# Six mixer weight units of a two-layer hybrid trunk: full-precision matmuls replaced by three rounded passes

**Trace summary.** One profiled execution on the slowest core, in us unless ns is written; L12 is line 12 of the kernel. 1 busy time (PEld: TensorE's weight loads), 2 busy tenths in 40 slices (PEclk: granted clock), 3 DMA queues, 4 the chain that ended last, 5 costly groups with the idle time before them and its releaser, 6 DMA issues.

```text
span 2035.8 us, 20432 instructions
## 1 busy us (share of the span) xinstructions
PE 1916.2 (94%) x8103; PEld 1373.6 (67%) x8103; DVE 1332.4 (65%) x1553; ACT 928.6 (46%) x1054; POOL 240.6 (12%) x225
## 2 busy tenths in 40 slices
PE   6999997998899999999989988999999999999996
PEld 5444856845588864457567456878788787878784
DVE  4597258421355537952663125988989898989895
ACT  4221144113344422301431144777777777777774
POOL 7470001101000046400020001000000000000010
PEclk7999998998899999999989988999999999999998
DMA  7333422026455244333310335999999999999992
GB/s 229 124 124 124 165 83 83 1 83 217 152 189 190 72 158 163 124 124 124 124 42 1 134 135 197 392 379 389 363 374 382 356 395 356 395 358 394 346 395 104
DMA packets 206446, 434.72 MB, mean 214 GB/s; under 512 B 8600, under 2 KB 47872, under 8 KB 206352
## 3 DMA queue, kind: packets, MB, share of 16 engines
q1 hardware_dynamic: 196464, 414.20, 56.2%
q0 software_dynamic: 5072, 16.90, 2.3%
q10 hardware_dynamic: 4816, 2.34, 0.4%
HBM read 422.93 MB, written 10.49 MB: 213 GB/s over the span
## 4 chain that ended last, share of the span: by engine, by line
PE 82%; DVE 11%; ACT 4%; issue 3%; DMA 1%; ACTq 1%; DVEq 0%; SPq 0%
PE bank L2012 22%; PE bank L2408 13%; PE bank L2410 13%; PE bank L2409 13%; PE bank L2005 6%; DVE split_e L1315 3%; PE bank L2211 1%; DVE phase L1525 1%; PE bank L2276 1%; ACT split_e L866 1%; PE bank L2278 1%; PE bank L2077 1%; PE bank L2270 1%; PE bank L2542 1%; DMA ring<-in_moe_w_up 1%
## 5 line engine op out<-in xcount | busy, mean ns | idle before, releaser
L1315 DVE TENSOR_TENSOR split_e<-ring,split_e 128x2048 fp32r<-128x2048 f32 x264 | 600.5, 2290 | 54.3 <-ACT split_e L866 54.3
L866 ACT ACTIVATE split_e<-ring 128x2048 fp32r<-128x2048 f32 x264 | 503.8, 1919 | 160.6 <-PE bank L2410 156.2
L2012 PE MATMUL bank<-ring,hT 128*128 128x512 f32 x768 | 336.5, 596 | 1.7 <-ACT hT L1105 1.7
L2408 PE MATMUL bank<-split_e,fx_e 128*128 128x512 f32 x704 | 278.7, 396 | 2.0 <-DVE fx_e L1866 2.0
L2410 PE MATMUL bank<-split_e,fx_e 128*128 128x512 f32 x704 | 274.7, 390 | 0.0
L2409 PE MATMUL bank<-split_e,fx_e 128*128 128x512 f32 x704 | 274.2, 389 | 0.0
L2012 PEld LDWEIGHTS bank<-ring,hT 128*128 128x128 f32 x768 | 144.2, 190 | 179.1 <-issue 176.9
L2408 PEld LDWEIGHTS bank<-split_e,fx_e 128*128 128x128 f32 x704 | 132.2, 188 | 28.2 <-DVE fx_e L1866 2.2
L2410 PEld LDWEIGHTS bank<-split_e,fx_e 128*128 128x128 f32 x704 | 132.2, 188 | 28.2
L2409 PEld LDWEIGHTS bank<-split_e,fx_e 128*128 128x128 f32 x704 | 132.3, 188 | 26.3
L2408 PE MATMUL bank<-split_e,f_actT_e 128*128 128x512 f32 x352 | 138.6, 394 | 9.5 <-DVE f_actT_e L1874 9.5
(11 more groups left out here) (453 smaller groups left out, 2722.2 us busy)
## 6 DMA issues: line engine op xcount, KB each, us to landing
ring<-in_moe_w_gate SPq DMA_DIRECT2D x40, 2048.0 KB, 11.5
ring<-in_moe_w_up SPq DMA_DIRECT2D x40, 2048.0 KB, 11.3
ring<-in_moe_w_down SPq DMA_DIRECT2D x40, 2048.0 KB, 11.6
ring<-in_w_in SPq DMA_DIRECT2D x28, 2048.0 KB, 7.9
ring<-in_ffn_w_gate SPq DMA_DIRECT2D x11, 1024.0 KB, 5.4
ring<-in_ffn_w_up SPq DMA_DIRECT2D x11, 1024.0 KB, 7.9
ring<-in_ffn_w_down SPq DMA_DIRECT2D x11, 1024.0 KB, 8.7
ring<-in_ssm_w_glu SPq DMA_DIRECT2D x8, 1024.0 KB, 6.2
```

Of the source, the lines that this page charges most:

```text
L866: nc.scalar.activation(split_e[j % NBUF][:, HI, :], ring[:, s * PIECE + i * HGRP:s * PIECE + (i + 1) * HGRP], ACT.Copy).then_inc(split_hi, 1)
L1315: V.tensor_tensor(split_e[j % NBUF][:, LO, :], ring[:, s * PIECE + i * HGRP:s * PIECE + (i + 1) * HGRP], split_e[j % NBUF][:, HI, :].bitca ...
L2012: last = mm(B[bank][:, :], src[:, k, t * P:(t + 1) * P], w[:, k, n0:n0 + 512], start=k == 0, stop=k == kt - 1)
L2408: mm(bank, a[HI], w[HI], start=first, stop=False)
```

**Starting point.**

| | before |
|---|---|
| median time | 2036.32 us |
| time of the profiled execution | 2037.58 us |
| its span | 2035.8 us |
| TensorE (PE) busy | 1916.2 us, 94% |
| VectorE (DVE) busy | 1332.4 us, 65% |
| ScalarE (ACT) busy | 928.6 us, 46% |
| mean DMA rate | 214 GB/s |
| share of the chain that ended last | PE 82%, DVE 11%, ACT 4% |
| line 2012 (`tokens_out`) in that chain | 22% of the span |

**Reference program.**

```python
for l in range(DEPTH):
    h = rms_norm(x, norm_mix[l])
    (q_m, k_m, v_m, u_s, q_g, k_g, v_g, a_g, b_g, z_g,
     gate_a, gate_b, gate_c) = split_columns(h @ w_in[l])
    ...
    y_a = moba_attention(q_m, k_m, v_m) @ w_up_moba[l]
    y_s = jax.nn.gelu(s5_ssm(u_s, ...))
    glu_a, glu_b = jnp.split(y_s @ ssm_w_glu[l], 2, axis=-1)
    y_b = glu_a * jax.nn.sigmoid(glu_b)
    ...
    y_c = o_g.reshape(b_, s_, GDN_WIDTH) @ w_up_gdn[l]
    merged = (jax.nn.sigmoid(gate_a) * y_a + jax.nn.sigmoid(gate_b) * y_b
              + jax.nn.sigmoid(gate_c) * y_c)
    x = x + merged @ w_out[l]
    x = x + cross_attention(...)
    x = x + (swiglu(...) if l % 2 == 0 else moe_swiglu(...))
return rms_norm(x, norm_final)
```

**Patch.** Each of the six units is split into 4 groups of 1024 columns, 24 groups per layer. ScalarE writes the high part of a group into a spare part of the ring (six places in turn), VectorE writes the rest in place over the group. The activations (`y`, the attention's output, the recurrence's output, `merged`) are also written as two parts: ScalarE (for `y`, VectorE) writes the high part from PSUM, and VectorE then subtracts it from the same bank for the rest. TensorE waits for the rests and makes three passes (`split_out`).

```diff
+            def split_out(l, j, bank, src, t, n0, width, first, last_pass, src_ready=None):
+                per_group = GRP // width
+                for k in range(4 * per_group):
+                    m = FIRST_SPLIT[j] + k // per_group
+                    if first and k % per_group == 0:
+                        pe.wait_ge(split_lo, unit_splits(l) + m + 1)
+                    if src_ready is not None:
+                        pe.wait_ge(x_lo, src_ready + k + 1)
+                    at = (k % per_group) * width + n0
+                    hi, lo = (v[:, at:at + 512] for v in (unit_hi(m), unit_lo(j, k // per_group)))
+                    a = [src[v][:, k, t * P:(t + 1) * P] for v in (HI, LO)]
+                    mm(B[bank][:, :], a[LO], hi, start=k == 0, stop=False)
+                    freed = mm(B[bank][:, :], a[HI], hi, start=False, stop=False)
+                    if last_pass and k % per_group == per_group - 1:
+                        freed.then_inc(split_used, 1)
+                    last = mm(B[bank][:, :], a[HI], lo, start=False, stop=k == 4 * per_group - 1)
+                return last
...
+            def unit_split_hi(l, j, groups):                      # ScalarE
+                for i in groups:
+                    m = FIRST_SPLIT[j] + i
+                    if i == 0:
+                        act.wait_ge(slot_full[j % NSLOT], slot_after_unit(l, j))
+                    if m >= 6:
+                        act.wait_ge(split_used, unit_splits(l) + m - 5)
+                    nc.scalar.activation(unit_hi(m), unit_raw(j, i), ACT.Copy).then_inc(split_hi, 1)
...
+            def unit_split_lo(l, j, groups):                      # VectorE
+                for i in groups:
+                    m = FIRST_SPLIT[j] + i
+                    dve.wait_ge(split_hi, unit_splits(l) + m + 1)
+                    V.tensor_tensor(unit_lo(j, i), unit_raw(j, i), unit_hi(m).bitcast(F32), ALU.subtract).then_inc(split_lo, 1)
```

Where ScalarE and VectorE do this:

```diff
                 for s in range(MH + 2):                            # ScalarE, block attention
...
                     if 2 <= s <= MH and s % 2 == 0:
                         glu_tanh(s // 2 - 1)
+                    if s == 4:
+                        unit_split_hi(l, U_GLU + 1, range(2, 4))
+                    if s in (5, 6):
+                        unit_split_hi(l, U_UPM, [s - 5])
+                    if s == 8:
+                        unit_split_hi(l, U_UPM, range(2, 4))
                     if 1 <= s <= MH:
                         moba_pT(s - 1)
...
                     moba_norm(h)                                   # VectorE, block attention
+                    if h == 3:
+                        unit_split_lo(l, U_GLU + 1, range(2, 4))
+                    if h == 5:
+                        unit_split_lo(l, U_UPM, range(2))
+                    if h == 7:
+                        unit_split_lo(l, U_UPM, range(2, 4))
                     if h % 2 == 1:
                         glu_branch(h // 2)
+                    if h >= 3 and h % 2 == 1:
+                        moba_lo((h - 3) // 2)
+                moba_lo(MH // 2 - 1)
...
                     nc.scalar.activation(o_tok[rows_, c // 2], ...).then_inc(o_evac, 1)
+                    unit_split_hi(l, U_UPG, [c])                   # ScalarE, recurrence, chunk c
...
+                    unit_split_lo(l, U_UPG, [c])                   # VectorE, recurrence, chunk c
 
                 dve.wait_ge(o_evac, NCHUNK * (l + 1))
...
                 last.then_inc(mg_ready, 1)                         # VectorE, merged is whole
+                unit_split_lo(l, U_OUT, range(2, 4))
+                for b in range(4):
+                    dve.wait_ge(x_hi, XS * l + X_MG + b + 1)
+                    V.tensor_tensor(merged_r[LO][:, 2 * b:2 * b + 2, :], B[4 + b][:, :].rearrange("p (c n) -> p c n", n=SEQ),
+                                    merged_r[HI][:, 2 * b:2 * b + 2, :].bitcast(F32), ALU.subtract).then_inc(x_lo, 1)
+                unit_split_lo(l, U_OUT + 1, range(2))
...
-                pe.wait_ge(mg_T, 4 * (l + 1))
+                pe.wait_ge(x_lo, XS * (l + 1))                     # TensorE
                 for n_ in range(2):
-                    arrived(l, U_OUT + n_)
-                    w = slot(U_OUT + n_)[:, 0:4096].rearrange("p (k w) -> p k w", w=512)
                     for t in range(NT):
                         if n_ == 1:
                             pe.wait_ge(wo_used, 4 * l + t + 1)
-                        tokens_out(t, hT[:, :, :], t, w, KD, 0).then_inc(wo_ps, 1)
+                        split_out(l, U_OUT + n_, t, merged_r, t, 0, 512, t == 0, t == 1).then_inc(wo_ps, 1)
```

More of the change, by code:

```diff
@@ L142, in take @@
                 return v
+        ring_at = next_at()
         ring = sb("ring", [P, NSLOT * SLOT])
@@ L153, in hybrid_trunk @@
         z_tok = sb("z_tok", [P, NT, W])
+        uT_at = next_at()
         uT = sb("uT", [P, NQ, SEQ])
+        yT_at = next_at()
         yT = sb("yT", [P, NQ, SEQ])
@@ L176, in hybrid_trunk @@
         causal = sb("causal", [P, 3 * P])
+        pad_at = next_at()
         b_pad = sb("b_pad", [P, 2, NS5, 2, 16])
@@ L325, in hybrid_trunk, with unit_hi, unit_raw, unit_lo @@
         HI, LO = 0, 1
+        ring_r = over("ring_r", [P, NSLOT * SLOT], ring_at)
+        y_r = [over("y_hi", [P, KW, SEQ], uT_at), over("y_lo", [P, KW, SEQ], yT_at)]
+        m_r = [over("m_hi", [P, KW, SEQ], pad_at), over("m_lo", [P, KW, SEQ], phase_at + 4 * 2 * KW * SEQ)]
+        KBEG_AT, VBETA_AT, KDEC_AT, EROW_AT = (12 * SEQ + (1 + i) * NT * GH * GD for i in range(4))
+        g_r = [over("g_hi", [P, KW, SEQ], phase_at + 4 * KBEG_AT), over("g_lo", [P, KW, SEQ], phase_at + 4 * KDEC_AT)]
+        merged_r = [over("merged_hi", [P, KD, SEQ], hT_at), over("merged_lo", [P, KD, SEQ], phase_at + 4 * EROW_AT)]
+        up_tmp = [phase[:, VBETA_AT + t * 512:VBETA_AT + (t + 1) * 512] for t in range(NT)]
+        def unit_hi(m):
+            i = (0, 1, 2, 4, 3, 5)[m % 6]
+            at = (i // 2) * SLOT + 4096 + (i % 2) * GRP
+            return ring_r[:, at:at + GRP]
+        def unit_raw(j, i):
+            return slot(j)[:, i * GRP:(i + 1) * GRP]
+        def unit_lo(j, i):
+            at = (j % NSLOT) * SLOT + i * GRP
+            return ring_r[:, at:at + GRP]
         gain_bc = gates[:, :, :].rearrange("p t n -> p (t n)")[:, 5 * D:6 * D]
@@ L354, in hybrid_trunk @@
         mtr_ps, mtr_ready = sem("mtr_ps"), sem("mtr_ready")
-        ms_ready, ms_neg, ms_exp, ms_norm, ms_tr, ms_pT, ms_o, ms_oT = (
-            sem(n) for n in ("ms_ready", "ms_neg", "ms_exp", "ms_norm", "ms_tr", "ms_pT", "ms_o", "ms_oT"))
+        ms_ready, ms_neg, ms_exp, ms_norm, ms_tr, ms_pT, ms_o = (
+            sem(n) for n in ("ms_ready", "ms_neg", "ms_exp", "ms_norm", "ms_tr", "ms_pT", "ms_o"))
         up_ps, up_used = sem("up_ps"), sem("up_used")
@@ L370, in hybrid_trunk @@
         diag_ready, row_rstd_ps = sem("diag_ready"), sem("row_rstd_ps")
-        og_ss, og_rs, og_ready, og_ps, og_T = sem("og_ss"), sem("og_rs"), sem("og_ready"), sem("og_ps"), sem("og_T")
-        mg_ready, mg_ps, mg_T, wo_ps, wo_used = sem("mg_ready"), sem("mg_ps"), sem("mg_T"), sem("wo_ps"), sem("wo_used")
+        og_ss, og_rs, og_ready, og_ps = sem("og_ss"), sem("og_rs"), sem("og_ready"), sem("og_ps")
+        x_hi, x_lo = sem("x_hi"), sem("x_lo")
+        mg_ready, mg_ps, wo_ps, wo_used = sem("mg_ready"), sem("mg_ps"), sem("wo_ps"), sem("wo_used")
         memn_ready, xk_ps, xk_sb = sem("memn_ready"), sem("xk_ps"), sem("xk_sb")
@@ L406, in experts_before, with unit_splits, splits_before @@
             return sum(experts(m) for m in range(l))
+        FIRST_SPLIT = {U_GLU: 0, U_GLU + 1: 4, U_UPM: 8, U_UPG: 12, U_OUT: 16, U_OUT + 1: 20}
+        UNIT_SPLITS = 24
+        def unit_splits(l):
+            return 6 * NCH * experts_before(l) + UNIT_SPLITS * l
+        def splits_before(l):
+            return unit_splits(l) + UNIT_SPLITS
+        X_M, X_G, X_MG, XS = 0, 4, 4 + NT, 8 + NT
         def gu_at(c, i):
@@ L544, in layer_units @@
                     elif l > 0:
-                        sp.wait_ge(split_lo, 6 * NCH * (experts_before(l) - 1) + down_at((9, 10, 8)[j], 1) + 1)
+                        sp.wait_ge(split_lo, 6 * NCH * (experts_before(l) - 1) + UNIT_SPLITS * l + down_at((9, 10, 8)[j], 1) + 1)
                     load(pieces, l, j)
@@ L555, in dense_chunks @@
                 down = down.rearrange("(c k p) n -> c p k n", p=P, k=FC // P)
-                first = 6 * NCH * experts_before(l)
+                first = splits_before(l)
                 def gate_up(c, s):
@@ L743, in _ @@
                         pool.dma_start(c_nat[:, c, :, h, :], w[l].rearrange("(q g) n s -> (g n) q s", q=NQ)).then_inc(bc_nat_in, 16)
-                if l == 0:
-                    nc.gpsimd.memset(b_pad[:, :, :, :, :], 0.0).then_inc(pad_ready, 1)
+                nc.gpsimd.memset(b_pad[:, :, :, :, :], 0.0).then_inc(pad_ready, 1)
                 nc.gpsimd.memset(cT, 0.0).then_inc(pad_ready, 1)
```

(77 more changed lines are left out.)

**Estimate beforehand.** TensorE was taken to bound the four changed places, save VectorE's convolution behind the attention's up projection. Per layer +2, about zero and −3.6 us made −1.6 us, −3 us in all; −7 us was taken, 2029 us, range 2011 to 2041 us.

**Outcome.** Slower: a run takes 0.79% more time than it did.

The kernel after takes 2049.93 us (median of 9 runs) where the kernel before takes 2033.67 us beside it: a ratio of 1.0079, 95% interval 1.0062 to 1.0096. It is slower, by about 16 us; the prediction was 2029 us, effectively no change, with a range that ended at 2041 us.

A forecast was written before the change was run, and what follows sets the result against it.

The forecast's parts named there:

- The step that failed: Recurrence: the last weight rest waits for ScalarE's high part before the norm starts, +2.2 us per layer.
- The forecast for the recurrence with its up projection: Recurrence's up projection, per layer: −3 us of matmuls, +2.2 us before the norm, +0.7 us for the activation's rest: about zero.
- stalls of 2 to 3 us at two heads: Block attention: high parts behind the gate's tanh, and VectorE's work before the next head's maximum, stall 2 to 3 us each.
- about 3 us behind the last: Block attention: after the last head, the same queue delays the up projection by about 3 us.
- a saving of 6 us in the gated unit's matmuls: Block attention: each head's four products shrink by about 0.75 us, 6 us per layer.
- the 0.7 us of the up projection: Attention's up projection: the faster projection gives only 0.7 us, as VectorE sets the pace.
- 0.75 us: Block attention: a head takes 5.61 us, and its four products shrink by about 0.75 us.
- -6 us of matmuls: Output: 32 products in three passes take 6 us less per layer.
- +2.4 us of rests standing ahead of it: Output: two weight rests stand ahead of the four rests of merged, which outlast ScalarE's copies, +2.4 us per layer.
- TensorE's saving per product: The places that change: a float32 product takes 0.87 us, three rounded passes 0.68 us.
- the forecast 36 us: TensorE: 96 products per layer, 192 in all, give it 36 us less to do.
- the -7 us that it took instead: Whole kernel: −7 us taken instead of the summed −3 us, since some stalls may hide better than counted.

**Why the prediction was wrong.**

The main cause of the slowdown is the place of one ScalarE operation in the recurrence. The high part of a weight group was written behind the copy of the chunk's output; VectorE's rest waited for it and, in VectorE's queue, stood ahead of the next chunk's new values, for which TensorE waited. The recurrence with its norm took 39.5 and 39.2 us instead of 30.9 us in the two layers, 16.9 us in all. With nothing changed but that the high part is written ahead of that copy, right behind the chunk's first matmul, both layers took 30.8 to 30.9 us, and the kernel went from 2049.93 us (1.0079 of the kernel before, interval 1.0062 to 1.0096) to 2028.29 us (0.9992, interval 0.9970 to 1.0014). The same operations still ran, as many of them and as long.

That is a rule of queues. The Trainium skill, page "PSUM — Partial Sum Buffer", section "Engine vs sequencer instructions", says that the queues of ScalarE, VectorE and GpSimd are strictly first in, first out. This trace agrees: VectorE idled for 3.70 us with the weight rest at the head of its queue; the input of the operation behind it was there for the last 0.6 us of that, and it began only when the rest was done, 1.8 us after its input had come.

Point by point:

- The step that failed is the recurrence. The prediction took its stage for a matter of the end: the last weight rest waits for ScalarE, which delays the norm by 2.2 us, measured 2.26 us. It put the same wait between the chunks at nothing and gave no reason. That wait comes three times per layer, and there it is on the path: in the first layer the three chunks behind the first took 9.03, 7.69 and 6.95 us instead of 6.05, 6.04 and 4.96 us. VectorE has over 3 us free in each chunk, enough for a subtraction of 1.23 us, but not at the time at which the order let it start. The forecast for the recurrence with its up projection was about zero; measured were +6.7 and +6.4 us per layer (8.6 and 8.3 us in the recurrence, 0.9 us at the transposes, -2.8 us in the projection).
- Part of that is TensorE's clock, which no term of the forecast held. It was granted in full (1.00) in this stage before, and at 0.87 after; with the high part written ahead of the copy, and the waits gone, it was 1.00 again in both layers. In the first layer TensorE was idle for 3.7 us more and busy for 4.9 us more with the same matmuls, which is how the 8.6 us divide in the records; no run takes away the one without the other. With the order of the kernel after, but the gated unit and the attention's up projection back in float32, the recurrence took 39.2 us at 0.91 in one layer and 42.1 us at 0.80 in the other, a difference of 2.9 us for the same work.
- In the block attention the stalls were sized rightly as a sum, and the saving was not. The forecast was stalls of 2 to 3 us at two heads and about 3 us behind the last, 7 to 9 us per layer, against a saving of 6 us in the gated unit's matmuls. (With the 0.7 us of the up projection these terms add up to between +0.3 and +2.3 us; the forecast gave +2 us.) Measured, TensorE was idle for 7.9 us more in either layer, but busy for only 2.0 us less in the first and 3.2 us less in the second. An undisturbed head became 0.64 us shorter and not 0.75 us, which is 5.1 us in eight heads; the granted clock of the stage, 1.00 before, was 0.92 and 0.97, which goes with the rest, though no run separates it. The attention came out at +5.8 and +4.7 us in the two layers. The stage behind it (up projection, convolution, inversion) changed by -2.4 us in both layers together, but with this projection in float32 it took 193.5 and 195.4 us in two runs, less than the 198.3 us before, so no run shows a gain there from the change.
- With the gated unit and the attention's up projection back in float32 the attention was at 44.7 us again, and the kernel took 2040.56 us, 1.0042 of the kernel before (interval 1.0024 to 1.0061): a real loss, but the smaller one.
- The output was nearly right: -6 us of matmuls and +2.4 us of rests standing ahead of it per layer were forecast, -3.6 us together. Measured were -5.7 and -4.0 us, and 1.8 us more for the transposes and parts ahead of it, in which TensorE waited 2.6 us for the rests: -3.9 and -2.2 us together.
- TensorE's saving per product was sized about right: 0.87 us in float32, 0.69 us in three passes. TensorE was busy for 22.6 us less in all; the recorded busy time counts overlaps and stretches at the lower clock, so it doesn't show the forecast 36 us by itself.
- The terms of the forecast added up to -3 us; the -7 us that it took instead had no term of its own behind it, only the thought that some stalls might hide better, and in the attention they did not.
- With the high parts written ahead of the copy, and the gated unit and the attention's up projection back in float32, the kernel took 2019.92 us, 0.9942 of the kernel before (interval 0.9921 to 0.9962). Three passes are left there in the recurrence's up projection and the output, and in these two places the saving is real: 11.4 us in the two layers when the waits ahead of them are taken off. In the kernel after, the order of the splitting work cost more than that in the recurrence alone, 16.9 us; whether order or amount cost it in the attention, no run shows.

**What to carry to other kernels.**

When work is slipped into an engine's free time, check when its input comes and not only how long the gap is: an operation at the head of an in-order queue whose input is late blocks all that stands behind it, and the loss shows on another engine, in a stage that the change doesn't touch. Put a producer at the earliest point at which its inputs and its buffer are ready, ahead of any wait that belongs to other work. In a loop, follow the path around a middle iteration: a delay seen at the last one can be in others too, as here in three of four chunks.

**What the runs showed of the hardware.**

The clock made a wait of 1.5 us dearer than it looks. After the first such wait in the recurrence, which ended at 410.15 us, TensorE fell to its lower level, 1.2 GHz: a pair of small matmuls that starts at 411.60 us is 0.43 us long, a like pair at 412.42 us is 0.69 us long. The chunk with the wait grew by 3.0 us, twice the wait, and the next chunk, in which TensorE shows no wait of note, still took 7.69 us at a granted clock of 0.77 instead of 6.04 us. With the high part written ahead of the copy, and so without the waits, the stage had a clock of 1.00 in both layers. The splitting work did not lower the clock by itself: it was all there in that run, and the stage took its 30.9 us.
